# A fourth buffer for rounded expert weights in the row steps of a two-layer hybrid decoder trunk

### What is the reference?

```python
def grouped_moe(h, router_w, router_bias, w_gate, w_up, w_down):
    t = h.reshape(-1, dm)
    scores = jax.nn.sigmoid((t @ router_w).astype(jnp.float32))
    sel = scores + router_bias.astype(jnp.float32)
    grp_score = lax.top_k(sel.reshape(ntok, N_EXPERT_GROUPS, EXPERTS_PER_GROUP), 2)[0].sum(-1)
    best = jnp.argmax(grp_score, axis=-1)
    ...
    for e in range(N_EXPERTS):
        hid = jax.nn.silu(t @ w_gate[e]) * (t @ w_up[e])
        out = out + combine[:, e:e + 1] * (hid @ w_down[e])
    return out.reshape(bsz, seq, dm)
```

### Which lines change?

In the row steps the rounded weights go through four buffers: the three of before and the first 2048 words of `PT`, which holds the attention probabilities and, until the dense steps are over, modulation weights. Unit 22 of the 96 is the first of the row steps. Units 22 to 24 keep the buffers and waits that they had; unit 25 takes the fourth buffer and waits only for the modulation sums (`sums_ready`); from unit 26 on the rounding of unit n waits until unit n-4 is read. TensorE and VectorE read the buffers by the same rule. Everything else is as before.

```diff
+ROW0 = PER_E * EPG - 2
+ROW_HIGHS = HIGHS + 1
+
+def high_at(n):
+    if n < ROW0 + HIGHS:
+        return n % HIGHS
+    turn = (n - ROW0) % ROW_HIGHS
+    return HIGHS if turn == HIGHS else (ROW0 + turn) % HIGHS
+
+def last_high(n):
+    if n == ROW0 + HIGHS:
+        return None
+    return n - HIGHS if n < ROW0 + HIGHS else n - ROW_HIGHS
...
+        w_high.append(part_of("PT", "w_high_PT", 0, [HK, W]))
...
-                    high = mixer_high[n] if isinstance(n, int) and n < MOE0 else w_high[slot % HIGHS]
+                    high = mixer_high[n] if n < MOE0 else w_high[high_at(n - MOE0)]
...
-                    act.wait_ge(units_read, l * UNITS_L + MOE0 + n - HIGHS + 1 + RING)
-                    A(w_high[n % HIGHS][:, :, :], ring[:, n % RING, :, :], ACT.Copy).then_inc(w_rounded, 1)
+                    if last_high(n) is None:
+                        act.wait_ge(sums_ready, l + 2)
+                    else:
+                        act.wait_ge(units_read, l * UNITS_L + MOE0 + last_high(n) + 1 + RING)
+                    A(w_high[high_at(n)][:, :, :], ring[:, n % RING, :, :], ACT.Copy).then_inc(w_rounded, 1)
...
-                    split_unit(MOE0 + n, n % RING, w_high[n % HIGHS])
+                    split_unit(MOE0 + n, n % RING, w_high[high_at(n)])
```

### What does the profiler show before the change?

The page is one execution under the profiler, slowest core; times in us unless marked ns, Lnnn a source line. Parts: engine busy times, 40 slices in busy tenths (PEclk is TensorE's granted clock), DMA queues, the critical chain, the costliest instruction groups (busy, mean ns, idle before and its releaser), DMA issues. The chain is left out here.

```text
span 1585.0 us, 18786 instructions
## 1 busy us (share of the span) xinstructions
PE 1414.6 (89%) x7456; PEld 1136.0 (72%) x7456; DVE 1170.3 (74%) x1292; ACT 792.4 (50%) x738; POOL 228.6 (14%) x190
## 2 busy tenths in 40 slices
PE   1897789998689999999988868899976999999998
PEld 1776677786589977766568757777865999776664
DVE  7598368884468879889857954788646765888886
ACT  3466434343354346667646553543424433566764
POOL 2644231110001100000016632011000000000000
PEclk9898999998799999999989989999987999999999
DMA  9633257981167879899955321688604655899994
GB/s 345 210 106 107 65 181 265 307 284 43 55 226 296 321 246 342 310 325 368 343 162 182 120 97 55 211 284 307 231 1 166 225 194 186 283 338 348 356 354 179
DMA packets 174744, 357.44 MB, mean 226 GB/s; under 512 B 12284, under 2 KB 18672, under 8 KB 173632
## 3 DMA queue, kind: packets, MB, share of 16 engines
q1 hardware_dynamic: 161856, 310.91, 56.7%
q0 software_dynamic: 12800, 45.32, 8.1%
HBM read 355.16 MB, written 1.05 MB: 225 GB/s over the span
## 5 line engine op out<-in xcount | busy, mean ns | idle before, releaser
L1519 DVE TENSOR_TENSOR w_low<-ring,w_high_qk_score 128x2048 fp32r<-128x2048 f32 x84 | 192.4, 2291 | 97.7 <-ACT w_high_qk_score L1077 63.7
L606 PE MATMUL bank<-h_high,w_low 128*128 128x256 f32 x864 | 245.9, 285 | 0.0
L1519 DVE TENSOR_TENSOR w_low<-ring,w_high_xbc_sc 128x2048 fp32r<-128x2048 f32 x82 | 187.9, 2292 | 74.8 <-ACT w_high_xbc_sc L1077 45.3
L1519 DVE TENSOR_TENSOR w_low<-ring,w_high_zu 128x2048 fp32r<-128x2048 f32 x82 | 187.7, 2288 | 19.9 <-ACT w_high_zu L1077 10.2
L605 PE MATMUL bank<-w_low,h_high 128*128 128x512 f32 (+2 forms) x480 | 186.3, 388 | 0.0
L1077 ACT ACTIVATE w_high_xbc_sc<-ring 128x2048 fp32r<-128x2048 f32 x64 | 122.8, 1918 | 95.3 <-PE bank L606 95.3
L606 PEld LDWEIGHTS bank<-h_high,w_low 128*128 128x128 f32 x864 | 166.2, 192 | 0.0
L1077 ACT ACTIVATE w_high_qk_score<-ring 128x2048 fp32r<-128x2048 f32 x64 | 122.7, 1918 | 79.6 <-PE bank L606 79.4
L1077 ACT ACTIVATE w_high_zu<-ring 128x2048 fp32r<-128x2048 f32 x64 | 122.5, 1913 | 71.3 <-PE bank L606 71.3
L605 PE MATMUL bank<-w_low,rows_high 128*128 128x512 f32 (+2 forms) x384 | 150.9, 393 | 0.0
L542 POOL TENSOR_TENSOR w_low<-ring,early_high 128x2048 fp32r<-128x2048 f32 (+1 forms) x28 | 125.4, 4492 | 94.2 <-ACT early_high L1085 94.2
(11 more groups left out here) (444 smaller groups left out, 3576.5 us busy)
## 6 DMA issues: line engine op xcount, KB each, us to landing
ring<-in_w_in SPq DMA_DIRECT2D x64, 1024.0 KB, 5.1
ring<-in_exp_w_gate SPq DMA_DIRECT2D x64, 1024.0 KB, 5.5
ring<-in_exp_w_up SPq DMA_DIRECT2D x64, 1024.0 KB, 5.9
ring<-in_exp_w_down SPq DMA_DIRECT2D x64, 1024.0 KB, 5.1
ada_buf<-in_ada_w POOLq DMA_DIRECT2D x40, 512.0 KB, 6.4
PT<-in_ada_w POOLq DMA_DIRECT2D x40, 512.0 KB, 6.7
ring<-in_w_branch SPq DMA_DIRECT2D x12, 1024.0 KB, 5.3
ring<-in_w_out SPq DMA_DIRECT2D x8, 1024.0 KB, 6.6
```

The source lines that it names most:

```text
L606: return mm(out_, ll, rh, start=False, stop=stop, skip_group_check=True)
L1519: V.tensor_tensor(w_low[:, slot, :, cols], ring[:, slot, :, cols], high[:, :, cols], ALU.subtract).then_inc(w_split, 1)
```

### How fast was the old version?

| what | value |
|---|---|
| time, median of 3 runs (lowest to highest) | 1589.67 us (1587.05 to 1593.85) |
| profiled execution: its own time, span | 1586.69 us, 1585.0 us |
| busy: TensorE matmul, VectorE, ScalarE, GpSimd | 89%, 74%, 50%, 14% |
| row steps of layer 2, 1356 to 1565 us: TensorE busy | 206.09 of 209 us, granted clock 1.00 |
| same stretch: VectorE, ScalarE busy | 180.82 us, 137.59 us |
| same stretch: DMA share, rate | 0.93, 332 GB/s |
| a row unit on TensorE (12 matmuls, 1345.91 to 1348.71) | 2.8 us |
| rounding a unit (ScalarE), splitting it (VectorE) | 1.92 us, 2.29 us |
| load of an expert unit, issue to landing, median | 5.1 to 5.9 us |

### What happened to the run time?

About level: a run takes 0.38% less time than it did.

The changed kernel takes 1586.24 us (median of 20 runs, 1578.09 to 1590.58) where the kernel before takes 1592.92 us (20 runs, 1586.95 to 1596.40). The ratio is 0.9962, 95% interval 0.9950 to 0.9973: faster by 0.38%, some 6 us.

A forecast was written before the change was run, and what follows sets the result against it. TensorE was taken to bind in the row steps, so only its gaps could shrink: about 2.4 us a layer, 4.8 us in all. The forecast was 1585 us, range 1580 to 1591.

The forecast's parts named there:

- TensorE binds, and the buffer can only take back its gaps: Row steps: TensorE multiplies nearly without a gap, 2.8 us a unit; about 8 us of gaps per layer, most staying.
- the waiting behind the third unit's split: Row steps after the first: third unit's late split delays the hidden rows' split; four gaps shrink 0.4 to 0.8 us each.
- the transposes do not move with the buffer: Row steps: transposes of the hidden rows come from TensorE's own order, so the fourth buffer does not move them.
- the earlier rounding meets loads, but cheaply: Row steps: loads asked for 5.6 us after issue, landing after 5.1 to 5.9; less than a microsecond needed.
- The feared case: Several of 22 later row steps: ScalarE's load waits delay hidden rows, adding some 10 us; slower by over 0.5%: chance 0.09.
- the largest gap, 2.30 us in the first row step: First row step, whose first three units keep old buffers: gap stays, VectorE being held by the dense sum, not a buffer.

### Why was the prediction right, and wrong about the largest gap?

The change lets ScalarE round the weights of a row unit once TensorE has read the unit four back, not three. The forecast was a little faster, by 4.8 us, most likely within 0.5%; measured is a ratio of 0.9962 (0.9950 to 0.9973), some 6 us. That the times lie closer still (1585 us forecast, 1586.24 us measured) is luck: the forecast started from 1589.67 us, a median of three runs, where twenty runs gave 1592.92 us.

**The main cause.** In a row step TensorE turns the hidden rows of the expert before, ScalarE rounds them, VectorE splits them, adds a sum and then splits the fourth unit, for which TensorE waits; in the last step it waits for the split of the hidden rows itself. With three buffers VectorE was still busy with the split of the third unit when the hidden rows were ready, and everything behind it came late by 0.4 to 0.7 us. With the fourth buffer it is through in time. TensorE's four gaps in layer 2 went from 1.36, 1.41, 1.16 and 1.85 us to 0.98, 0.74, 0.49 and 1.19, in all 2.38 us less, and the row steps of both layers became 5.06 us shorter (452.14 us where they took 457.20). With the fourth buffer kept and the earlier rounding taken away the ratio was 0.9993 (0.9977 to 1.0009) and the gaps were the old ones; with the earlier rounding given to six of the 74 row units of a layer alone it was 0.9961 (0.9945 to 0.9977).

**That TensorE binds, and the buffer can only take back its gaps: right.** A unit takes 2.8 us on TensorE, rounding and splitting 1.92 + 2.29 us, and three buffers give 5.6 us for them. With two buffers (2.8 us of lead) the kernel took 1714.76 us in its one execution, 123 us more, near the 115 us worked out from those numbers alone (0.8 us for each of 144 units). The step from two to three buffers is worth 123 us, the one from three to four 6.

**That only the waiting behind the third unit's split goes, 0.4 to 0.8 us in each of four gaps, 2.4 us a layer: right,** 2.32 us in layer 2. Layer 1 gave 2.74 us, as it has a fifth such gap (0.92 us, now 0.30), which the sum left out though the five waits of layer 1 had been read. Whether the remaining microsecond of the 6 is more than scatter stays open: the interval reaches from 4.3 to 8.0 us, and the row steps account for 5.06.

**That the transposes do not move with the buffer: right,** and this is where the lead goes. ScalarE's wait for the transposes of the hidden rows grew from 13.3 to 47.6 us over the row steps of layer 2, and VectorE waits 17.4 us behind it. Both run a unit ahead and then stand still until TensorE comes to the transposes in its own order.

**That the earlier rounding meets loads, but cheaply: right.** Waits of ScalarE for a load appeared in the row steps of layer 2, seven of them with 5.2 us in all (2.2, 1.4, 0.8, 0.6 and 0.2 us in the lines of the trace), none over 1.5 us; layer 1 has 3.9 us of them. The feared case, ScalarE held so long on a load that the hidden rows come late (1600 us), did not happen: no gap of TensorE grew in either layer.

**That the largest gap, 2.30 us in the first row step, is a matter of the dense sum on VectorE and not of a buffer: wrong about the buffer.** It did stay, so the forecast of the time was not hurt, but for another reason: units 22 to 24 still waited by the old rule. With the fourth buffer used from unit 22 on, the gap was gone in both layers, although the same dense sum of 2.47 us was still on VectorE ahead of the split. The kernel had a ratio of 0.9937 (0.9916 to 0.9959), and the row steps of both layers took 448.21 us where they took 457.20 before and 452.14 with the change. The sum was still part of the chain: by the trace of the kernel before, its 2.47 us out of the way would have let the split end at 1353.75 us, before TensorE asked at 1354.02 (an estimate; no run took the sum away). So the lateness had two parts, and the prediction named one and ruled the other out. The reading went wrong by looking only at the instruction right in front of the late split. Above the sum and the split of the last hidden values stood, on VectorE, the split of unit 24, held by a rounding that had waited 3.68 us for a buffer from which TensorE was still multiplying the third dense expert's down weights.

The Trainium skill, "Perfetto Trace Analysis", section "Optimization Strategy", says that the same gap, repeated over a stretch on the engine that ought to be saturated, can mean that there was no room for the next tile, buffers being one of the reasons. This trace agrees in part: of the gaps that recur in the row steps of layer 2, 1.36, 1.41 and 1.16 us, one more buffer left 0.98, 0.74 and 0.49. The gap of 2.30 us, which an earlier use of the buffer removed, stands only once in each layer, where the row steps begin.

### What carries over to other kernels?

Count buffers by time: the lead that they give (units of the binding engine between release and use) against the chain that fills them. Where the lead covers the chain, a further buffer is worth only what the gaps of the binding engine show, and in this kernel it was worth most for its number of units at the change of phase, where the units before take longer (5.6 us where a row unit takes 2.8). To find what a gap is owed to, follow the late engine's queue back to its last idle time and see what ended that, not the instruction just in front of the gap.

### What did the runs show that was not expected?

Unit for unit, the buffer counted most at the change of phase: the three units 22 to 24, given the fourth buffer too, brought 3.93 us in the row steps, against 5.06 us for all the others together. And six units of 74 can carry nearly the whole gain of a change that touches all of them (4.31 of 5.06 us).
